# Moving sixteen small column products behind a norm wait, and unread products in TensorE's waits, in a two-layer transformer trunk

## The chip, the cores and the metric

The kernel runs on one core of one Trainium2 chip. The metric is the device time of one execution in microseconds; the time of a kernel is the median of its runs. A core has TensorE (PE, with its weight loads shown apart as PEld), VectorE (DVE), ScalarE (ACT), GpSimd (POOL) and SyncE (SP), each with a queue of its own that works in order, and semaphores between them.

## The reference

A trunk of two layers works on 256 tokens of width 1024, in float32. For each layer a condition vector c gives a modulation, and the change touches how one part of it is computed:

```
mod = silu(c) @ ada_w[i] + ada_b[i]                     # 6 x 1024
sh1, sc1, g1, sh2, sc2, g2 = split(mod, 6)
h = rmsnorm(x, norm_g[i,0]) * (1 + sc1) + sh1
proj = h @ w_in[i]                                      # attention heads + mLSTM heads
mixed = concat(attention(proj), mlstm(proj))
y = mixed @ w_out[i]                                    # the output projection
x = x + g1 * rmsnorm(y, norm_g[i,1])
h = rmsnorm(x, norm_g[i,2]) * (1 + sc2) + sh2
y = swiglu(h)            if i == 0                      # dense, 3584 wide
y = top-2-of-8 experts   if i == 1
x = x + g2 * rmsnorm(y, norm_g[i,3])
```

## The kernel before, in words

**Tiles.** The 256 tokens are two tiles of 128 partitions (NT = 2). All large products are float32 split by hand in a high and a low part: ScalarE copies a weight quarter of 128x1024 to w_hi (L525), VectorE subtracts to w_lo (L877), and TensorE forms three products hi*hi, hi*lo and lo*hi (function `three`, L1387 to L1389). Weights stream from HBM on SP's queue into 14 slots of `raw`, in the order of a list (`PLAN`); a slot comes free when `raw_used` has counted its quarter. Four slots hold split quarters, and `w_used` frees them.

**Order of the stages.** First the layer-0 modulation, then per layer: `mixer(l)` with 28 quarters of the input projection, the attention and mLSTM work beside it, and the output projection in eight quarters: four (`OUT_FIRST`) that need the attention half of the mixed rows, four (`OUT_LAST`) that need the mLSTM half. After layer 0's mixer comes the dense FFN in 84 quarters, after layer 1's mixer the router and eight experts of 84 quarters each.

**Around the change.** In TensorE's `mixer(l)` (L1619), behind `OUT_FIRST`, `turn_half` (L1415) turns the mLSTM half with transposes through the identity (L1422). In layer 0 `ada_reduce(6..9)` follows at once. Each call of it is four products with one moving column (function `columns`, L1446; `mm` is L1392), which sum an accumulated piece of the modulation over partitions and so give 4 columns of sh2 or sc2. They go into PSUM bank 6. Sixteen products are 32 records of the trace, since a float32 product that isn't split by hand shows as two. Then come the `OUT_LAST` quarters, tile 0 first (its end raises `y_first`), then tile 1. Their outputs are in banks 4 and 5 for tile 0 and 2 and 3 for tile 1.

**The norm between.** ScalarE's and VectorE's `between_layers` (L549, L1032) follow for each tile: square sum of y (L545), root (L539), reciprocal (L892), y times gain and gate (L1024), the residual add (L1027), square sum of x, root, reciprocal, and xn (L897), which raises `xn_ready`. In layer 0 they also split the FFN's first three quarters. TensorE's `turn` (L1400) transposes xn of tile 0, then waits for xn of tile 1 and transposes that, into banks 0, 1, 6 and 7 (`SIDES`). `split_turned` (L583 on ScalarE, L902 on VectorE) applies scale and shift (L595, from modA and modcol), copies to hT_hi (L598) and subtracts to hT_lo (L907), bank by bank. The first FFN quarter in layer 0, or the 24 router products `small_rows(2)` (L1456) in layer 1, waits for the second of the four hT_lo; those for the later banks wait for the third and fourth.

**What the modulation waits for.** In layer 0 VectorE adds the bias to the new columns (`mod_columns`, L953) and forms modA (`mod_scale`, L959) before `between_layers`, which raises `ada_taken` to 7. ScalarE's `split_turned` and TensorE's `turn` wait for this 7. The accumulators of three of the four pieces lie in `grow[:, 1]` and `grow[:, 2]`, which GpSimd's `gate_row_loads` (L457) fill again once `x_added` is 2.

```
for i in range(NT):                                  # TensorE, mixer(l)
    for n, q in OUT_LAST:
        ...
    if i == 0:
        ins.then_inc(sem("y_first"), 1)
if l == 0:
    pe.wait_ge(sem("ada_taken"), 7)
turn("xn_ready", (4 * l + 3, 4 * l + 4), SIDES)
```

Of the kernel before, what the change touches and what calls it, by code (L numbers as in the profile page):

```python
# [172 lines left out]
def trunk(nc, x, c, rel_bias, ada_w, ada_b, norm_g, w_in, gate_b, conv_w, conv_b, lam_vec, attn_norm_g,  # L173
          mlstm_norm_g, w_out, ffn_w1, ffn_w3, ffn_w2, router_w, moe_w1, moe_w3, moe_w2, tables, out):
    with ExitStack() as ctx:
# [5 lines left out]
        def sem(name):  # L181
            if name not in sems:
                sems[name] = ctx.enter_context(nc.semaphore(name))
            return sems[name]
# [11 lines left out]
        K = sb("K", [P, 1024])  # L196
# [86 lines left out]
        PS = ctx.enter_context(nc.psum_tensor("PS", [P, 8, 512], F32))  # L283
# [163 lines left out]
        @block.gpsimd  # L447
        def _(pool):

            pool.dma_start(lamc[0:N_BUCKETS, 4:4 + H], rel_bias).then_inc(sem("rel_loaded"), 16)  # L450
            gw_load(pool, 0)
            pool.dma_start(lamrow, lam_vec.rearrange("l f d -> (l f) d").partition_broadcast(P)
                           ).then_inc(sem("lam_loaded"), 16)
            pool.dma_start(gbias[:], gate_b.rearrange("l t h -> (t h) l"), allow_slow_non_contiguous=True
                           ).then_inc(sem("gbias_loaded"), 16)

            def gate_row_loads(l, sub, g, n):  # L457

                at = (2 + 3 * sub) * D
                pool.dma_start(grow[:, g, :], ada_b[l, at:at + D].partition_broadcast(P)  # L460
                               ).then_inc(sem(f"grow_loaded{2 * l + sub}"), 16)
                pool.dma_start(ngb[:, n, :], norm_g[l, 1 + 2 * sub, :].partition_broadcast(P)
                               ).then_inc(sem(f"grow_loaded{2 * l + sub}"), 16)

            pool.dma_start(tokens, tables[:, 1536:1538]).then_inc(sem("tokens_loaded"), 16)

            pool.wait_ge(sem("bias_rows_copied"), 1)
            pool.dma_start(scratch[:, :, :].rearrange("h p n -> p h n"), brows).then_inc(sem("bias_stored"), 16)
            pool.wait_ge(sem("bias_stored"), 16)
            for h in range(H):  # L470
                skew = bass.AP(scratch, h * P * 384 + P - 1, [[383, P], [1, S]])
                pool.dma_start(biasT[:, h, :], skew).then_inc(sem("bias_loaded"), 16)

            pool.wait_ge(sem("ada_taken"), 4)
            gate_row_loads(0, 0, 0, 3)
            pool.wait_ge(sem("gw_split"), 1)
            gw_load(pool, 1)

            def stabilisers(l):

                pool.wait_ge(sem("gate_ready"), l + 1)
                pool.dma_start(stab_rows[l], grows[0:H, 3, :]).then_inc(sem("stab_stored"), 16)
                pool.wait_ge(sem("stab_stored"), 16 * (l + 1))
                pool.dma_start(decays[:, :, 0:S], stab_rows[l].partition_broadcast(P)).then_inc(sem("stab_loaded"), 16)

            stabilisers(0)
            pool.wait_ge(sem("x_added"), 2)
            gate_row_loads(0, 1, 1, 0)
            gate_row_loads(1, 0, 0, 1)
            gate_row_loads(1, 1, 2, 3)  # L490

            pool.wait_ge(sem("gw_split"), 2)
            gw_load(pool, 2)
            stabilisers(1)

            for i in range(NT):
                pool.wait_ge(sem("xn_ready"), 7 + i)
                pool.dma_start(xn_rows[i * P:(i + 1) * P, :], xn[:, i, :]).then_inc(sem("rows_stored"), 16)
            pool.wait_ge(sem("rows_stored"), 16 * NT)
            for n in range(NE):  # L500
                pool.wait_ge(sem("slots_ready"), n + 1)
                pool.indirect_dma_start(xr, None, xn_rows[:, :], bass.IndirectOffsetOnAxis(ap=slot_tok, axis=0)
                                        ).then_inc(sem("rows_fetched"), 16)
# [361 lines left out]
        def _(dve):  # L865
# [14 lines left out]
            def plan_quarter(p, q):  # L880
                lo_quarter(raw[:, RAW_AT[p, q] % RAW, :], SPLIT_AT[p, q], SPLIT_AT[p, q] + 1)
# [68 lines left out]
            def mod_columns(l, n, count, bank):  # L950

                c = slice(4 * n, 4 * (n + count))
                after(nc.vector.tensor_tensor(modcol[:, c], PS[:, bank, c],  # L953
                                              colT[:, 1, 48 * l + c.start:48 * l + c.stop], ALU.add))
# [163 lines left out]
            def mixer(l):  # L1118
# [62 lines left out]
                    plan_quarter(("out", l, n), q)  # L1181
                split_mixed(l, 1, MLSTM_TURNED)
                plan_quarter(("out", l, OUT_LAST[3][0]), OUT_LAST[3][1])
                if l == 0:
                    dve.wait_ge(sem("ada_summed"), 7)
                    mod_columns(0, 6, 4, 6)
                    mod_scale(0, 1).then_inc(sem("ada_taken"), 1)
                else:
                    split_gates(2, None)
                between_layers(l, 0, 2 * l, ("ffn", 0, 0) if l == 0 else None, OUT_BANKS)  # L1190
                split_turned()

            def extras(ps, q):
# [190 lines left out]
        def _(pe):  # L1384
# [12 lines left out]

            turned = [0]

            def turn(src_sem, counts, banks):  # L1400

                for i in range(NT):
                    pe.wait_ge(sem(src_sem), counts[i])
                    if i == 0 and turned[0]:
                        pe.wait_ge(sem("hT_lo_done"), turned[0])
                    for b in range(4):
                        for j in range(2):
                            k = 2 * b + j
                            ins = nc.tensor.transpose(PS[:, banks[b], j * S + i * P:j * S + (i + 1) * P],
                                                      xn[:, i, k * P:(k + 1) * P], ident)  # L1410
                        if i == NT - 1:
                            ins.then_inc(sem("turned"), 1)
                turned[0] += 4
# [22 lines left out]
            def ada_reduce(n):  # L1436

                pe.wait_ge(sem("raw_used"), RAW_AT[("ada", 0, n), 3] + 1)
                acc = early_acc(n)
                if n // 2 == 2:  # L1440
                    if n == 5:
                        pe.wait_ge(sem("ada_taken"), 5)
                    return mm(PS[:, PROBS_BANK, :], ones, acc)
                return columns(acc, PS[:, 5 if n < 4 else 6, 4 * n:4 * n + 4])

            def columns(acc, dst):  # L1446
                for j in range(4):
# [171 lines left out]
            def mixer(l):  # L1619
                for s in range(4 * len(W_IN)):  # L1620
                    n, q = divmod(s, 4)
                    if q == 0:
                        piece_free(l, n)
                    b = 2 * (n % 2)
                    w = SPLIT_AT[("in", l, n), q]
                    pe.wait_ge(sem("raw_used"), RAW_AT[("in", l, n), q] + 1)
                    if n == 0:
                        split_ready(q)
                    if W_IN[n][0] in FEATURE_MAJOR:
                        ins = feature_quarter(w, q, b)  # L1630
                    else:
                        ins = token_quarter(w, q, (b, b + 1))
                    ins.then_inc(sem("w_used"), 1)
                    beside(l, s)

                for n, q in OUT_FIRST:
                    pe.wait_ge(sem("raw_used"), RAW_AT[("out", l, n), q] + 1)
                    half_ready(q)
                    if (n, q) == (1, 0):
                        pe.wait_ge(sem("den_taken"), l + 1)  # L1640
                    token_quarter(SPLIT_AT[("out", l, n), q], q, [OUT_BANKS[i][n] for i in range(NT)]).then_inc(sem("w_used"), 1)
                turn_half("mixed_ready", l, 1, MLSTM_TURNED)
                if l == 0:
                    for n in range(6, 10):
                        ins = ada_reduce(n)
                    ins.then_inc(sem("ada_summed"), 1)
                for i in range(NT):
                    for n, q in OUT_LAST:
                        pe.wait_ge(sem("raw_used"), RAW_AT[("out", l, n), q] + 1)
                        half_ready(q)  # L1650
                        ins = token_quarter(SPLIT_AT[("out", l, n), q], q, [OUT_BANKS[j][n] for j in range(NT)], [i])
                        if i == NT - 1:
                            ins.then_inc(sem("w_used"), 1)
                    if i == 0:
                        ins.then_inc(sem("y_first"), 1)
                if l == 0:
                    pe.wait_ge(sem("ada_taken"), 7)
                turn("xn_ready", (4 * l + 3, 4 * l + 4), SIDES)

            def hidden_quarter(ps, q, tile=None):  # L1660

# [180 lines left out]
```

## Time and profile before

| | |
|---|---|
| median of 3 runs | 1636.75 us (1632.74 to 1638.09) |
| the profiled execution, its own time | 1633.56 us |
| its span, first to last instruction | 1631.8 us |
| mean granted TensorE clock | 0.969 of full |
| PE busy | 1536.1 us (94%) |
| DVE busy | 1383.3 us (85%) |
| ACT busy | 1128.2 us (69%) |
| chain that ended last | PE 80%, DVE 11%, ACT 5%, issue 3% |

The span is 1.8 us shorter than the execution's own time. A granted clock of 1.00 is 2.4 GHz and one of 0.50 is 1.2 GHz. Times in rows count from the start of the span. In the chain of waits a matmul is shown by its share of the chain (the distance to the next), while the timeline shows its whole duration, which overlaps the next one's.

### The profile page before, as it was taken

The numbers are of one execution on the slowest core, as the hardware profiler recorded it, in microseconds if no ns is written. First come the engines' busy times: TensorE is split into PE (matmuls) and PEld (weight loads), VectorE is DVE, ScalarE is ACT, GpSimd is POOL, SyncE is SP. The second block draws the span as 40 slices with busy tenths as digits, with TensorE's granted clock in tenths as the row PEclk, the third lists the DMA queues.
The fourth block names the chain that finished last, engine by engine and source line by source line (L and its number), as shares of the span: only waits on it lengthen the run. The fifth ranks groups of instructions, "written<-read, shape, count | busy, mean of one in ns | idle before, by whom it ended". The sixth has DMA issues, their size and how long they took to land.

```text
span 1631.8 us, 23369 instructions
## 1 busy us (share of the span) xinstructions
PE 1536.1 (94%) x7413; PEld 1278.6 (78%) x7413; DVE 1383.3 (85%) x1625; ACT 1128.2 (69%) x1422; POOL 29.4 (2%) x38
## 2 busy tenths in 40 slices
PE   3888899999999976999999999999999999999996
PEld 2787777888798765888888888888888888888884
DVE  6898677888666755989989989999999999999997
ACT  2565554444456656788788788788888788888785
POOL 1000000000000000000000000000000000000000
PEclk8899889999989997999999999999999999999998
DMA  9986388999734435999999999999999999999980
GB/s 348 383 287 194 110 306 296 323 336 331 248 105 156 142 103 182 359 367 373 360 367 371 361 369 369 360 369 368 365 367 367 363 371 364 361 373 367 363 328 27
DMA packets 224812, 500.13 MB, mean 306 GB/s; under 512 B 16594, under 2 KB 16852, under 8 KB 224756
## 3 DMA queue, kind: packets, MB, share of 16 engines
q1 hardware_dynamic: 219360, 485.55, 83.4%
q0 software_dynamic: 3600, 12.17, 1.9%
q10 hardware_dynamic: 1796, 1.71, 0.3%
q8 instruction: 30, 0.49, 0.1%
q14 instruction: 26, 0.21, 0.0%
HBM read 496.47 MB, written 2.89 MB: 306 GB/s over the span
## 4 chain that ended last, share of the span: by engine, by line
PE 80%; DVE 11%; ACT 5%; issue 3%; DMA 1%; DVEq 0%; ACTq 0%; SPq 0%
PE PS L1387 25%; PE PS L1389 24%; PE PS L1388 24%; PE PS L1392 4%; DVE w_lo L877 4%; PE PS L1698 2%; ACT w_hi L525 2%; DVE area L937 1%; DMA raw<-in_ada_w 1%; DVE grow L937 1%; DVE area L979 1%; DVE hT_lo L1318 1%; ACT L525 1%; ACT xn L545 1%; DVE area L1024 0%
## 5 line engine op out<-in xcount | busy, mean ns | idle before, releaser
L877 DVE TENSOR_TENSOR w_lo<-raw,w_hi 128x1024 fp32r<-128x1024 f32 x604 | 723.4, 1221 | 121.9 <-ACT w_hi L525 107.1
L525 ACT ACTIVATE w_hi<-raw 128x1024 fp32r<-128x1024 f32 x604 | 626.6, 1057 | 251.8 <-PE PS L1389 245.8
L1387 PE MATMUL PS<-w_hi,hT_hi 128*128 128x512 f32 x1280 | 511.1, 399 | 23.4 <-DVE area L979 8.2
L1389 PE MATMUL PS<-w_hi,hT_lo 128*128 128x512 f32 x1280 | 503.0, 393 | 0.0
L1388 PE MATMUL PS<-w_lo,hT_hi 128*128 128x512 f32 x1280 | 502.7, 393 | 0.0
L1387 PEld LDWEIGHTS PS<-w_hi,hT_hi 128*128 128x128 f32 x1280 | 243.4, 190 | 80.2 <-DVE w_lo L877 13.4
L1389 PEld LDWEIGHTS PS<-w_hi,hT_lo 128*128 128x128 f32 x1280 | 242.8, 190 | 52.1
L1388 PEld LDWEIGHTS PS<-w_lo,hT_hi 128*128 128x128 f32 x1280 | 243.8, 191 | 49.3 <-issue 0.2
L877 DVE TENSOR_TENSOR w_lo<-area,w_hi 128x1024 fp32r<-128x1024 f32 x224 | 265.9, 1220 | 17.0 <-ACT w_hi L525 11.8
L525 ACT ACTIVATE w_hi<-area 128x1024 fp32r<-128x1024 f32 x224 | 233.2, 1061 | 31.0 <-PE PS L1389 30.8
L1387 PE MATMUL PS<-w_hi,sT_hi 128*128 128x512 f32 x560 | 222.6, 398 | 0.9 <-DVE sT_lo L1204 0.9
L1389 PE MATMUL PS<-w_hi,sT_lo 128*128 128x512 f32 x560 | 218.5, 390 | 0.0
L1388 PE MATMUL PS<-w_lo,sT_hi 128*128 128x512 f32 x560 | 217.7, 389 | 0.0
L1389 PEld LDWEIGHTS PS<-w_hi,sT_lo 128*128 128x128 f32 x560 | 105.1, 188 | 22.6
L1387 PEld LDWEIGHTS PS<-w_hi,sT_hi 128*128 128x128 f32 x560 | 105.2, 188 | 21.6 <-issue 1.7
L1388 PEld LDWEIGHTS PS<-w_lo,sT_hi 128*128 128x128 f32 x560 | 105.3, 188 | 20.4
L937 DVE SCALAR_TENSOR_TENSOR area<-raw,cact,area 128x512 f32<-128x512 f32 x140 | 104.9, 749 | 8.6 <-DMA raw<-in_ada_w 5.5
L780 ACT ACTIVATE sT_hi<-PS 128x512 fp32r<-128x512 f32 x70 | 41.2, 599 | 58.5 <-PE PS L1698 58.5
L1387 PE MATMUL PS<-hT_hi,w_hi 128*128 128x256 f32 x256 | 76.4, 298 | 5.3 <-DVE hT_lo L907 5.3
L1388 PE MATMUL PS<-hT_lo,w_hi 128*128 128x256 f32 x256 | 73.6, 288 | 0.0
L1389 PE MATMUL PS<-hT_hi,w_lo 128*128 128x256 f32 x256 | 73.6, 287 | 0.0
L1387 PEld LDWEIGHTS PS<-hT_hi,w_hi 128*128 128x128 f32 x256 | 50.3, 197 | 9.0 <-issue 8.7
(212 smaller groups left out, 1105.2 us busy)
## 6 DMA issues: line engine op xcount, KB each, us to landing
raw<-in_moe_w SPq DMA_DIRECT2D x448, 512.0 KB, 5.4
area<-in_moe_w SPq DMA_DIRECT2D x224, 512.0 KB, 5.6
raw<-in_ada_w SPq DMA_DIRECT2D x96, 512.0 KB, 5.9
raw<-in_ffn_w SPq DMA_DIRECT2D x84, 512.0 KB, 5.0
raw<-in_w_in SPq DMA_DIRECT2D x56, 512.0 KB, 5.4
raw<-in_w_out SPq DMA_DIRECT2D x16, 512.0 KB, 3.4
grow<-in_ada_b POOLq DMA_DIRECT2D x4, 512.0 KB, 7.7
area<-in_norm_g POOLq DMA_DIRECT2D x4, 512.0 KB, 9.0
```

Of the source, the lines that this page charges most:

```text
L525: nc.scalar.activation(w_hi[:, w % SPLIT, :], src, ACT.Copy).then_inc(sem("hi_ready"), 1)
L545: after(nc.scalar.activation(junk, src, ACT.Square, accum_out=small[:, i:i + 1]))
L780: ins = nc.scalar.activation(sT_hi[:, :, ps.turned_cols(ch, b)], PS[:, ps.turn_bank(b), :].rearrange("p (a b) -> p a b", a=4), ACT.Copy)
L877: nc.vector.tensor_tensor(w_lo[:, w % SPLIT, :], src, w_hi[:, w % SPLIT, :], ALU.subtract).then_inc(sem("raw_used"), 1)
L937: ins = nc.vector.scalar_tensor_tensor(acc, v[:, j, :], cact[:, k:k + 1], acc, ALU.mult, ALU.add)
L979: ins = nc.vector.scalar_tensor_tensor(qk[:, n, tap:S], psv[:, 0:S - tap], wt, qk[:, n, tap:S], ALU.mult, ALU.add)
L1318: nc.vector.scalar_tensor_tensor(ye_lo, PS[:, 4:6, :].rearrange("p n (a b) -> p (n a) b", b=P), gcur[:, 2:3], ye_hi, ALU.mult, ALU.subtrac ...
L1387: nc.tensor.matmul(dst, a_hi, b_hi, start=start, stop=False, skip_group_check=True)
L1388: nc.tensor.matmul(dst, a_hi, b_lo, start=False, stop=False, skip_group_check=True)
L1389: return nc.tensor.matmul(dst, a_lo, b_hi, start=False, stop=stop, skip_group_check=True)
L1392: return nc.tensor.matmul(dst, a, b, start=start, stop=stop, skip_group_check=True)
L1698: ins = nc.tensor.transpose(PS[:, ps.turn_bank(b), f * P:(f + 1) * P], hidden[:, b, f * P:(f + 1) * P], ident)
```

## The change

It does four things.

1. In layer 0 the 16 column products leave their place ahead of `OUT_LAST` and run inside `turn`, behind the transposes of tile 0 and ahead of TensorE's wait for xn of tile 1 (new argument `meanwhile`). They write bank 5 instead of 6. VectorE takes them behind `between_layers`.
2. In layer 1 TensorE runs four unread products in that same place: `keep_busy(4)`, each the identity against 512 columns of the constants, float32, into bank 4.
3. In both layers two more such products follow the transposes of tile 1: `keep_busy(2)`.
4. TensorE's wait for `ada_taken` 7 moves behind `turn`, and GpSimd waits for it ahead of its gate row loads.

```diff
@@ gpsimd
             pool.wait_ge(sem("x_added"), 2)
+            pool.wait_ge(sem("ada_taken"), 7)
             gate_row_loads(0, 1, 1, 0)
@@ vector, mixer(l)
                 plan_quarter(("out", l, OUT_LAST[3][0]), OUT_LAST[3][1])
+                if l == 1:
+                    split_gates(2, None)
+                between_layers(l, 0, 2 * l, ("ffn", 0, 0) if l == 0 else None, OUT_BANKS)
                 if l == 0:
                     dve.wait_ge(sem("ada_summed"), 7)
-                    mod_columns(0, 6, 4, 6)
+                    mod_columns(0, 6, 4, 5)
                     mod_scale(0, 1).then_inc(sem("ada_taken"), 1)
-                else:
-                    split_gates(2, None)
-                between_layers(l, 0, 2 * l, ("ffn", 0, 0) if l == 0 else None, OUT_BANKS)
                 split_turned()
@@ tensor
+            def keep_busy(n):
+                for _ in range(n):
+                    mm(PS[:, 4, :], ident, K[:, 0:512])
+
-            def turn(src_sem, counts, banks):
+            def turn(src_sem, counts, banks, meanwhile=None):
                 for i in range(NT):
+                    if i == 1 and meanwhile is not None:
+                        meanwhile()
                     pe.wait_ge(sem(src_sem), counts[i])
@@ tensor, ada_reduce
-                return columns(acc, PS[:, 5 if n < 4 else 6, 4 * n:4 * n + 4])
+                return columns(acc, PS[:, 5, 4 * n:4 * n + 4])
@@ tensor, mixer(l)
                 turn_half("mixed_ready", l, 1, MLSTM_TURNED)
-                if l == 0:
-                    for n in range(6, 10):
-                        ins = ada_reduce(n)
-                    ins.then_inc(sem("ada_summed"), 1)
                 for i in range(NT):
                     ...
+                def meanwhile():
+                    if l:
+                        return keep_busy(4)
+                    for n in range(6, 10):
+                        ins = ada_reduce(n)
+                    ins.then_inc(sem("ada_summed"), 1)
+
+                turn("xn_ready", (4 * l + 3, 4 * l + 4), SIDES, meanwhile)
                 if l == 0:
                     pe.wait_ge(sem("ada_taken"), 7)
-                turn("xn_ready", (4 * l + 3, 4 * l + 4), SIDES)
+                keep_busy(2)
```

## Rows read from the trace of the kernel before

**Rows 1.** The page, the span in 40 slices: TensorE's granted clock in tenths.
```profile
PEclk8899889999989997999999999999999999999998
```

**Rows 2.** All that TensorE's matmuls waited for in the dense FFN (212 to 452 us): us, times, longest.
```profile
PE PS L1387 <- DVE sT_lo L1204: 3.5, 2, 2.7
```

**Rows 3.** Waits inside the experts (650 to 1620 us).
```profile
ACT w_hi L525 <- PE PS L1389: 112.1, 320, 2.2
```

**Rows 4.** The chain of waits in layer 0: start us, us on the chain, what.
```profile
177.37 0.88 PE PS L1422 x8
178.24 3.47 PE PS L1392 x32
181.71 0.34 PE PS L1387
...
188.96 1.12 ACT xn L545 x2
```

**Rows 5.** The same chain at the same place of layer 1.
```profile
588.41 0.67 PE PS L1422 x6
...
591.00 0.47 PE PS L1387
...
596.74 1.12 ACT xn L545 x2
```

**Rows 6.** Stretches of layer 0: us, busy of PE, PEld, DVE, ACT, POOL, clock, DMA share, GB/s.
```profile
178.20:181.60 3.40, 3.40 (x34) 3.40 (x32) 2.65 (x5) 2.38 (x5) 0.00 (x0) 1.00 0.67 249
...
182.10:185.70 3.60, 3.60 (x10) 2.84 (x9) 0.02 (x1) 0.00 (x0) 0.00 (x0) 0.53 0.49 146
...
196.80:202.30 5.50, 0.06 (x2) 0.02 (x1) 4.91 (x7) 2.55 (x5) 2.27 (x4) 0.72 0.57 185
...
207.20:212.60 5.40, 5.40 (x13) 4.29 (x14) 2.61 (x3) 3.15 (x6) 0.00 (x0) 0.50 0.95 385
```

**Rows 7.** Timeline of layer 0: modA today, and the transposes of tile 0.
```profile
181.96 0.17 DVE L959 SCALAR_TENSOR_TENSOR modA<-modcol,colT 128x8 f32<-128x8 f32 x1
...
195.78 1.06 PE L1409 MATMUL PS<-K,xn 128*128 128x128 f32 x8 [1.42 <-issue]
```

**Rows 8.** The chain of waits in layer 0 from xn of tile 1 on.
```profile
201.48 0.76 DVE xn L897
...
202.29 0.70 PE PS L1409 x2
...
203.06 1.03 ACT area L595 x2
...
207.19 0.77 PE PS L1387
```

**Rows 9.** A stretch of later column products, behind the dense FFN.
```profile
456.00:462.70 6.70, 6.70 (x33) 6.70 (x34) 3.81 (x5) 1.45 (x3) 0.00 (x0) 0.50 0.50 154
```

**Rows 10.** Timeline: weight loads of float32 products with 512 moving columns.
```profile
467.94 0.34 PEld L1392 LDWEIGHTS PS<-area,K 128*128 128x128 f32 x1 [0.52 <-issue]
...
468.80 0.22 PEld L1392 LDWEIGHTS PS<-area,K 128*128 128x128 f32 x1 [0.52 <-issue]
469.26 0.19 PEld L1392 LDWEIGHTS PS<-area,K 128*128 128x128 f32 x1 [0.24 <-issue]
```

**Rows 11.** Timeline of layer 1: transposes of both tiles, first and last router product.
```profile
603.58 1.09 PE L1409 MATMUL PS<-K,xn 128*128 128x128 f32 x8 [1.44 <-DVE xn L897]
...
609.20 1.97 PE L1409 MATMUL PS<-K,xn 128*128 128x128 f32 x8 [4.52 <-DVE xn L897]
...
614.10 0.37 PE L1387 MATMUL PS<-hT_hi,gw_hi 128*8 128x256 f32 x1 [2.93 <-DVE hT_lo L907]
...
616.40 0.69 DVE L907 TENSOR_TENSOR hT_lo<-area,hT_hi 128x512 fp32r<-128x512 f32 x1 [0.88 <-ACT hT_hi L598]
...
618.97 0.32 PE L1389 MATMUL PS<-hT_hi,gw_lo 128*8 128x256 f32 x1
```

**Rows 12.** A stretch of layer 1's router products.
```profile
614.10:617.00 2.90, 2.90 (x14) 1.79 (x15) 1.29 (x2) 2.82 (x6) 0.00 (x0) 0.50 0.01 3
```

## The prediction

> **What bounds the kernel now.** I read the page first, for TensorE's granted clock over the span: it is at nine tenths or more from the seventeenth slice to the last but one, and lower in slices 1, 2, 5, 6, 12 and 16 of 40.8 us each, where the mixers and the norms are [rows 1]. Then I read who waits for whom in the two long stages. In the dense FFN TensorE's matmuls wait 3.5 us in 240 [rows 2], and in the experts it is ScalarE that waits for TensorE, with no wait for a weight load among the longest [rows 3]. So the long stages run at TensorE's pace, and a microsecond saved ahead of them should arrive at the end. What the change touches are two short stretches, where I read the chain of waits, once for each layer, since layer 1 runs the same code without the column products and so is a control that the trace itself holds.
>
> In layer 0 the transposes of the mLSTM half start at 177.37, the 32 records of column products take 3.47, and the norm of tile 0 starts at 188.96: 11.59 us [rows 4]. In layer 1 the same way takes 596.74 - 588.41 = 8.33 us [rows 5]. The difference, 3.26 us, has two parts. The first `OUT_LAST` product starts 181.71 - 177.37 = 4.34 after the transposes in layer 0 and 591.00 - 588.41 = 2.59 in layer 1, so 1.75 is order: part of the columns lies beside the wait for hT_lo, the rest in front of the weights. The remaining 1.51 is clock: it was full while the columns ran and 0.53 in the 3.6 us of dense products behind them [rows 6].
>
> The second half of each stretch is a chain through ScalarE and VectorE: in layer 0 from 188.96 to the first FFN product at 207.19, which is 18.23 us [rows 4, 8]. TensorE mostly idles. Its clock falls there (0.72 over 196.8 to 202.3) and the first 5.4 us of FFN products run at 0.50, 13 records in a time that holds 24 at the other level [rows 6]. At 0.43 us a record in place of 0.227 this costs 13 x 0.2 = 2.6 us. In layer 1 the 24 router products run at 0.50 too [rows 12].
>
> **Part 1, the columns leave their place: -3.3 us.** With them gone layer 0 should look like layer 1: 8.33 in place of 11.59. The order part, 1.75, is sure. The clock part, 1.5, I count as well, since layer 1 passes this place without a dip [rows 5], but a dip there may come by chance of timing; the ends are 1.7 and 3.3.
>
> **Part 2, the columns in their new place: 0 us.** They start behind tile 0's transposes, which end at 196.84, and xn of tile 1 ends at 202.24 [rows 7, 8]: 5.4 us of room, which moves as a whole by part 1. At full clock the 32 records take 3.47 [rows 4]. At half clock a record took 6.70 / 33 = 0.20 [rows 9], so 32 take 6.5, 1.1 more than the room. The clock before fell within the gap, late enough that most of the columns would be done: I take 0 and keep +1.1 as the end. VectorE now adds the columns behind xn of tile 1: two instructions of 0.17 and two turns of a semaphore [rows 7], near 0.4 us, so ready at about 202.24 + 0.42 = 202.66, while ScalarE starts on the first turned bank at 203.06 [rows 8]. Covered with 0.4 to spare; if the spare goes, ScalarE's L595 is late by what is missing, and with it every later bank. Ahead of the norm VectorE loses the same two instructions, where it waited for ScalarE anyway.
>
> **Part 3, GpSimd's wait: 0 us.** `x_added` 2 comes with the end of L1027, just ahead of the 201.48 of xn [rows 8], and `ada_taken` 7 now about 1.5 us behind it, but both some 3.3 earlier than before. Behind it stand four small issues into `grow` and the gains, whose first reader is the end of the dense FFN, over 200 us later.
>
> **Part 4, two unread products behind the turn in layer 0: -1.1 us.** What one costs is read from the weight loads of another float32 product with 512 columns: records start 0.86 apart (467.94 to 468.80) and then 0.46 apart (468.80 to 469.26), as the clock returns [rows 10]. So a product of two records costs 1.7 us at half and 0.86 to 0.92 at full clock, and two cost 3.4 or 1.7 to 1.8. Tile 1's transposes start at 202.29 [rows 8]; their twin in layer 1 took 1.97 [rows 11], eight at 0.21 and the overlap of the last, so the next product could start near 204.0, and the first FFN product starts at 207.19 [rows 8]: a hole of 3.2. At half clock the two overrun it by 0.2; at full they fit. For that price TensorE streams without a hole from the turn on. Before, the clock came back 5.4 us after the dense products began. If it comes back as long after the stream begins, and the stream now begins with the unread products, 3.4 us sooner, some 2.0 to 2.2 us of FFN products stay at half rate: 5 of 13 records, a loss of 1.0 in place of 2.6. That the clock returns behind such products the trace shows once: it did so in the middle of the float32 sums at 468.8 [rows 10]. So -1.6 + 0.2, taken as -1.1 with allowance for where the return falls; ends -2.6 (no low product left) and +0.5.
>
> The Trainium skill ("TensorE: Matmul & The Clock Gate", Back-to-back issue gap) gives an issue gap of N/2.4 + 2.5 ns for the fast clock, 216 ns for 512 columns. By that rule taken for each product the two would take 0.4 us, nothing could overrun, and the sum would be 0.2 lower; the trace disagrees for float32, where a product of 512 columns took two records of 0.46.
>
> **Part 5, six unread products in layer 1: -1.4 us.** The first four start behind tile 0's transposes (603.58 + 1.09 = 604.67) and have until 609.20 [rows 11], 4.5 us. At full clock they take 4 x 0.86 = 3.4 and fit with 1.1 left; at half they take 6.8 and tile 1's turn is 2.3 late. Tile 0's eight transposes took 1.09 and tile 1's 1.97 [rows 11], so the clock fell between them; with products from 604.67 on, the hole in dense work shrinks to the 2.5 us from 602.14 (603.58 less 1.44 idle), and I take full. Then the two behind the turn need 1.7 of the 3 us up to 614.10, and the router products find a full clock. Today 24 of them take 618.97 + 0.32 - 614.10 = 5.2 us, 0.21 each [rows 11, 12]. At twice the rate they are bound by hT_lo instead: the last six wait for the one that ends at 617.09 [rows 11], and end near 617.9, 1.4 sooner. The first pair of transposes also takes 0.35 and not 0.70 [rows 8], 0.3 more for the chain. I take -1.4 of the -1.7; ends -1.7 and +2.3.
>
> **Sum.** -3.3 + 0 + 0 - 1.1 - 1.4 = -5.8 us, from an own time of 1633.56 (span 1631.8 and 1.8 around it) to 1627.8. The profiled execution is 3.2 below the median of 1636.75, so the same step from the median gives **1631.0 us**. A measurement of this kernel can tell about 0.3% from no change, 4.9 us here: the forecast, 0.35%, lies just beyond.
>
> **Rivals.**
> *A, only the order counts.* The columns leave (-1.7 to -3.3) and the unread products bring nothing: the clock dips at another place near by, or falls all the same. For it: the clock fell right behind the column products before [rows 6], and layer 0's wait is still filled with just these. Against it: rows 10. Time 1636.75 - 2.6 = 1634.1. Chance 0.27.
> *B, all of it.* No low clock in front of the FFN: -3.3 - 2.6 - 1.7 = -7.6, so 1629.2. Chance 0.14.
> *C, the filler stands in the way.* The mechanism is the half clock while TensorE works through its filler. It issues in order, so the turn of tile 1 and the first real products queue behind it: columns +1.1, layer 1's four products +2.3, the pairs +0.2 and, behind a late turn, up to 0.5; with 1.7 saved by order, -1.7 + 1.1 + 2.3 + 0.7 = +2.4, so 1639.2. It decides if the clock falls at the beginning of the gap: the columns overrun once fewer than about 5 in 32 ran at full rate, layer 1's four products once over 1.1 us of the 4.5 is lost. Chance 0.10; the change is then slower, though by less than 0.3% unless dips elsewhere add to it.
> *D, given back later.* The FFN or the experts end no sooner because weights or VectorE bound them: 1636.8. Against it: rows 2 and 3. Chance 0.07.
> The forecast has 0.42.
>
> **How the numbers follow.** Dips of the clock at other stalls (six slices show them [rows 1]) cost up to 1.5 us each, as after the columns, and every shift of the work can add or remove one, so each case carries about 1.5 to either side. The forecast case spans 1629 to 1633, B reaches to 1627, A to 1636. The range 1627.0 to 1636.0 leaves out C and part of D, in all under 0.2. Faster by over 0.3% (below 1631.8) is 0.36 of the forecast's 0.42, B's 0.14 and 0.04 of A: 0.54. Slower by over 0.3% (above 1641.7) is a quarter of C and a little of D: 0.04. The rest, 0.42, lies between.
>
> **What would show it.** Part 1: y of tile 0 is ready 8.3 us behind the start of the mLSTM turn in layer 0, and no stretch at 0.5 follows. Part 2: the 32 column records end before xn of tile 1, and ScalarE's first L595 still waits for the transposes, not for modA. Part 4: fewer than 13 FFN records at 0.43 us spacing, and the first starts at most 0.2 late against the last L907 it waits for. Part 5: the router products 0.11 apart and their end 3.5 us behind the first, while tile 1's transposes still wait for xn. It is wrong if TensorE's unread products end behind xn of tile 1 or behind the second hT_lo, if the half-rate stretches are as long as before, or if the FFN and the experts take longer by what the front has saved.

## The result and the profile after

The changed kernel takes 1626.35 us in the median of 5 runs (1623.94 to 1626.56), beside 1633.82 us of the kernel before (5 runs, 1632.13 to 1638.09). The medians lie 7.5 us apart, where 5.8 was forecast, and 1626.35 is 0.65 us below the range. The ratio of the two kernels, estimated from their runs and not the quotient of these medians, is 0.9946 with an interval of 0.9928 to 0.9964, which is 8.8 us (5.9 to 11.8).

Some words come again below. The turn of a tile is its eight transposes in front of the FFN or the router; the mLSTM turn is the transposes of the mLSTM half, and a hidden turn those of the FFN's hidden rows. The filler is what TensorE runs between the turns of tile 0 and tile 1: the 32 column records in layer 0, the four unread products in layer 1. The pair is the two unread products behind the turn of tile 1. A dip is a stretch in which TensorE works at the granted clock 0.50. The kernel after has one to nine more lines than the kernel before, so L1389 there is L1390 here.

Chain of waits after, layer 0 (its lines answer to [rows 4, 8]):

```profile
178.29 0.67 PE PS L1431 x6
...
186.64 1.12 ACT xn L546 x2
...
199.16 0.76 DVE xn L898
...
199.97 1.97 PE PS L1418 x8
201.94 3.30 PE PS L1393 x4
```

The norm starts 186.64 - 178.29 = 8.35 us behind the mLSTM turn, where it took 11.59. Behind xn the chain now runs through TensorE itself: the eight transposes, then the unread pair, then the FFN. The same stretch in the timeline (filler, the new modA, ScalarE's first use of it, the pair, the first FFN products):

```profile
194.34 2.74 PE L1393 MATMUL PS<-K,grow 128*128 128x1 f32 x24
...
196.94 1.03 PE L1393 MATMUL PS<-K,area 128*128 128x1 f32 x8
...
200.04 0.17 DVE L960 SCALAR_TENSOR_TENSOR modA<-modcol,colT 128x8 f32<-128x8 f32 x1
200.75 1.02 ACT L596 ACTIVATE area<-PS,modcol,modA 128x256 f32<-128x256 f32 x2 [1.82 <-PE PS L1418]
...
201.74 3.50 PE L1393 MATMUL PS<-K 128*128 128x512 f32 x4
...
204.87 0.60 PE L1388 MATMUL PS<-w_hi,hT_hi 128*128 128x512 f32 x1
205.31 0.40 PE L1389 MATMUL PS<-w_lo,hT_hi 128*128 128x512 f32 x1
```

The columns end near 198.0, 2 us ahead of the end of xn of tile 1. modA is ready at 200.21, half a microsecond before ScalarE needs it, and ScalarE's idle time still ends with the transposes. The second FFN record starts 0.44 behind the first, and the next at 0.23: one record at half clock, where there were thirteen [rows 6]. Stretches after (columns as in [rows 6]):

```profile
196.70:199.00 2.30, 1.27 (x12) 1.18 (x11) 1.98 (x3) 1.44 (x3) 0.00 (x0) 0.82 0.40 152
...
201.00:203.50 2.50, 2.50 (x8) 1.46 (x7) 0.69 (x1) 2.44 (x6) 2.50 (x6) 0.50 0.87 271
203.50:206.00 2.50, 2.50 (x8) 1.27 (x6) 1.08 (x2) 2.47 (x6) 0.39 (x1) 0.70 0.93 206
206.00:210.00 4.00, 4.00 (x19) 3.34 (x18) 2.86 (x4) 3.10 (x5) 0.00 (x0) 1.00 1.02 406
```

The clock fell behind the columns and came back near 205, about 3.3 us after the pair had begun. Layer 1, timeline of TensorE (answers to [rows 11]):

```profile
596.06 1.09 PE L1418 MATMUL PS<-K,xn 128*128 128x128 f32 x8 [1.44 <-DVE xn L898]
596.99 3.60 PE L1393 MATMUL PS<-K 128*128 128x512 f32 x8
601.68 1.09 PE L1418 MATMUL PS<-K,xn 128*128 128x128 f32 x8 [1.09 <-DVE xn L898]
602.61 1.88 PE L1393 MATMUL PS<-K 128*128 128x512 f32 x4
...
606.33 0.28 PE L1388 MATMUL PS<-hT_hi,gw_hi 128*8 128x256 f32 x1 [1.84 <-DVE hT_lo L908]
...
609.38 0.28 PE L1388 MATMUL PS<-hT_hi,gw_hi 128*8 128x256 f32 x1 [0.71 <-DVE hT_lo L908]
```

Both turns take 1.09 (1.09 and 1.97 before). The four products are eight records here; they end at 600.59, 1.1 ahead of the turn of tile 1. The router products now catch up with VectorE: the last six wait for the fourth hT_lo. Before, that hT_lo was done at 617.1 and the last router product started at 618.97.

The table cuts profiled executions at the first record of the same work. Each number is a distance between two such starts in us (S8 runs to the end of the span). The instructions inside a row's stretch are the same in all kernels except where the change or the experiment touches them. The dense FFN between S4 and S5 and the experts between S7 and S8 have no row. b1 and b2 are further profiles of the kernel before, e5 and e13 of the kernel after.

| stretch | before | b1 | b2 | after | e5 | e13 |
|---|---|---|---|---|---|---|
| S0 start to mLSTM turn, layer 0 | 177.20 | 177.72 | 177.73 | 178.13 | 177.59 | 177.43 |
| S1 to the turn of tile 0 | 18.57 | 18.54 | 16.94 | 15.28 | 15.25 | 15.26 |
| S2 to the first FFN product | 11.41 | 11.41 | 11.41 | 11.46 | 11.46 | 11.45 |
| S3 to the first hidden turn | 35.41 | 35.18 | 35.06 | 32.86 | 32.75 | 32.73 |
| S4 to the second hidden turn | 27.14 | 27.17 | 27.16 | 27.15 | 27.18 | 25.58 |
| S5 end of FFN to mixer(1) | 31.37 | 31.36 | 31.43 | 30.64 | 30.81 | 30.87 |
| S6 mixer(1) to its mLSTM turn | 118.54 | 118.53 | 116.84 | 116.61 | 116.56 | 116.58 |
| S7 to the last router product | 30.71 | 30.66 | 29.74 | 29.23 | 29.22 | 29.23 |
| S8 last expert product to end | 18.13 | 18.15 | 19.38 | 19.41 | 19.34 | 19.30 |

The change touches S1, S2, S3 and S7. From before to after they give -3.29, +0.05, -2.55 and -1.48, in all -7.3. The rest of the span's -7.2 lies where the instructions are the same: S0 +0.93, S4 and S5 -0.7, S6 -1.93, the experts +0.5 and S8 +1.28. They nearly cancel in this pair. S5 and S6 also vary among kernels that are the same up to there: in e8, S5 is 31.36 and S6 118.50. S8 isn't so loose. It is 1.1 to 1.3 longer in all ten profiles of kernels that have both pairs (after, e5, e13 and the seven experiments that keep them), as in b2, and short in before, b1 and the four experiments that lack one pair or both. What differs is the clock of TensorE's last eight records, behind a wait for VectorE that all have. Stretch of before, then of after:

```profile
1611.40:1616.00 4.60, 2.62 (x12) 1.85 (x10) 1.47 (x2) 1.11 (x1) 0.00 (x0) 1.00 0.01 2
...
1607.90:1611.30 3.40, 3.25 (x8) 2.49 (x8) 1.23 (x2) 1.49 (x2) 0.00 (x0) 0.50 0.03 7
```

From the last router product to the end the profiles took 1012.8, 1012.6 and 1015.6 us before, and 1014.6, 1014.3 and 1014.3 after. With S7 added, layer 1 from its mLSTM turn to the end took 1043.5, 1043.3 and 1045.4 before, and 1043.8, 1043.6 and 1043.5 after. So what S7 gains doesn't show at the end, except against b2.

### The profile page after: what moved, and what is told of

It is laid out like the page before. It is cut to its first block, busy times and chain, and to the rows that moved or that the text cites. A ratio compares the mean times of both kernels' runs of the same rounds, so it can differ in the third digit from the quotient of the medians.

```text
span 1624.6 us, 23402 instructions
## 1 busy us (share of the span) xinstructions
PE 1535.9 (95%) x7429; PEld 1276.0 (79%) x7429; DVE 1383.6 (85%) x1625; ACT 1128.3 (69%) x1422; POOL 29.1 (2%) x38
## 4 chain that ended last, share of the span: by engine, by line
PE 79%; DVE 12%; ACT 5%; issue 3%; DMA 1%; DVEq 0%; ACTq 0%; SPq 0%
PE PS L1388 24%; PE PS L1390 24%; PE PS L1389 24%; PE PS L1393 4%; DVE w_lo L878 4%; PE PS L1712 2%; ACT w_hi L526 2%; DVE area L938 1%; DVE grow L938 1%; DMA raw<-in_ada_w 1%; DVE area L980 1%; DVE hT_lo L1319 1%; ACT L526 1%; ACT xn L546 1%; DVE area L1025 0%
## 5 line engine op out<-in xcount | busy, mean ns | idle before, releaser
L1390 PE MATMUL PS<-w_hi,hT_lo 128*128 128x512 f32 x1280 | 501.7, 392 | 0.0
L1389 PE MATMUL PS<-w_lo,hT_hi 128*128 128x512 f32 x1280 | 501.0, 391 | 0.0
L1390 PEld LDWEIGHTS PS<-w_hi,hT_lo 128*128 128x128 f32 x1280 | 241.7, 189 | 51.5
L878 DVE TENSOR_TENSOR w_lo<-area,w_hi 128x1024 fp32r<-128x1024 f32 x224 | 266.1, 1221 | 16.9 <-ACT w_hi L526 11.8
L1389 PEld LDWEIGHTS PS<-w_lo,hT_hi 128*128 128x128 f32 x1280 | 242.0, 189 | 48.9 <-issue 0.2
L1390 PE MATMUL PS<-w_hi,sT_lo 128*128 128x512 f32 x560 | 218.5, 390 | 0.0
L1389 PE MATMUL PS<-w_lo,sT_hi 128*128 128x512 f32 x560 | 217.7, 389 | 0.0
L1390 PEld LDWEIGHTS PS<-w_hi,sT_lo 128*128 128x128 f32 x560 | 105.1, 188 | 22.6
L1389 PEld LDWEIGHTS PS<-w_lo,sT_hi 128*128 128x128 f32 x560 | 105.4, 188 | 20.4
L1389 PE MATMUL PS<-hT_lo,w_hi 128*128 128x256 f32 x256 | 73.4, 287 | 0.0
L1390 PE MATMUL PS<-hT_hi,w_lo 128*128 128x256 f32 x256 | 73.4, 287 | 0.0
```

What stands on the lines that cost most here:

```text
L878: nc.vector.tensor_tensor(w_lo[:, w % SPLIT, :], src, w_hi[:, w % SPLIT, :], ALU.subtract).then_inc(sem("raw_used"), 1)
L1389: nc.tensor.matmul(dst, a_hi, b_lo, start=False, stop=False, skip_group_check=True)
L1390: return nc.tensor.matmul(dst, a_lo, b_hi, start=False, stop=stop, skip_group_check=True)
```

## The experiments

Medians are set beside runs of the kernel before on the same chip in the same set.

### e1_order_only and e3_fillers_only: the change cut in two

e1 leaves out all unread products. e3 keeps them and puts the columns back in their old place, in bank 6.

e1:

```diff
                     if l:
-                        return keep_busy(4)
+                        return
@@
-                keep_busy(2)
```

e3 (shown in part), in which `keep_busy(4)` of layer 1, `keep_busy(2)` and GpSimd's wait are left of the change, and VectorE's `mod_columns` and TensorE's wait for it stand as before:

```diff
                 turn_half("mixed_ready", l, 1, MLSTM_TURNED)
+                if l == 0:
+                    for n in range(6, 10):
+                        ins = ada_reduce(n)
+                    ins.then_inc(sem("ada_summed"), 1)
```

> The kernel after without any unread product: only the move of the columns is left. My theory (the step of 7.5 us is 3.3 from the move, about 2.5 from the pair in layer 0 and about 1.5 from the six in layer 1): 3.3 us faster than before, and in the trace y of tile 0 is ready 8.35 us behind the mLSTM turn in layer 0, 3 to 5 us of FFN products run at half clock behind the norm, and layer 1's router products run at 0.21 us each. Rival (the products bring nothing, the move and chance made the whole step): 6 to 7.5 us faster than before, level with the kernel after.

> The unread products alone: the columns stand at their old place ahead of OUT_LAST, all six and two unread products are in. My theory: 4 us faster than before (2.5 + 1.5), and 3.3 slower than the kernel after; layer 0 shows 11.6 us (9.9 if no dip of the clock follows the columns) from the mLSTM turn to the norm. Rival (the products bring nothing): level with before within 1 us.

e1: 1628.61 us (12 runs) beside 1632.57 (29 runs), ratio 0.9976 (0.9964 to 0.9989), 4.0 us faster. e3: 1629.61 (12 runs), 0.9982 (0.9971 to 0.9993), 3.0 us faster. Neither interval reaches 1, so both halves are real. Together they make 7.0, where 3.3 and 4 were expected. The rival that the products bring nothing falls. In e1's profile S1 is 15.25 like after, S3 34.19 and S7 30.73. Stretches of e1 in front of the FFN and at the router:

```profile
204.40:207.40 3.00, 2.96 (x7) 2.41 (x8) 1.34 (x2) 2.94 (x6) 0.00 (x0) 0.50 0.97 321
...
608.50:613.40 4.90, 4.89 (x24) 2.96 (x24) 1.38 (x2) 3.50 (x6) 0.00 (x0) 0.50 0.17 26
```

Only the first 3 us of the FFN's products run at half clock here, not the 5.4 of [rows 6], with no unread product to shorten it. So the time from the first FFN product to the return of the clock isn't fixed, and it doesn't take a pair to shorten it. In e3 the columns run ahead of `OUT_LAST`, and the dense products behind them are at full clock. Chain of waits, then stretches:

```profile
178.67 3.47 PE PS L1393 x32
```

```profile
181.80:185.20 3.40, 3.40 (x18) 2.87 (x18) 0.72 (x3) 0.00 (x0) 0.00 (x0) 1.00 0.52 150
```

S1 is 16.94, so the order is worth 16.94 - 15.26 = 1.7 and the dip of [rows 6] the other 1.6.

### b1_before_again and b2_before_again: the kernel before, twice more

> The kernel before, unchanged, for a second profile. My theory (every execution of the same instructions carries its own half-rate stretches, and the first profile of before had an unlucky one in front of the FFN): the stretch from the mLSTM turn of layer 0 to y of tile 0 is 11.6 or, without the dip, 10.0 us, and the first 35.4 us of the FFN come out between 34.1 and 35.4. Rival (the dips are the program's own): both stretches as in the first profile within 0.1 us.

> The kernel before once more, the same expectation: with two more profiles it shows how far the same stretches vary without any change.

1633.61 and 1632.60 us. b1 repeats the first profile, dip by dip (S1 18.54, S6 118.53). b2 has no dip behind the columns (S1 16.94), none in mixer(1) (S6 116.84), a shorter one at the router (S7 29.74) and one more at the end (S8 19.38). Stretch of b2 behind the columns:

```profile
181.90:186.00 4.10, 4.10 (x21) 3.45 (x21) 0.72 (x3) 0.00 (x0) 0.00 (x0) 1.00 0.47 135
```

The two profiles are of one kernel on one chip. So neither theory holds whole: the dips aren't the program's own, nor are they new in each execution. S3, 35.1 to 35.4 in all three, varies less than I expected.

### e2_pairs_only, e4_no_pairs, e9_pair_layer0, e11_pair_layer1: which product pays

e2 is as e1, but `keep_busy(2)` stays. e4 leaves out `keep_busy(2)` alone:

```diff
-                keep_busy(2)
```

e9 (e11 has `l == 1` in its place), with the four of layer 1 out as in e1:

```diff
-                keep_busy(2)
+                if l == 0:
+                    keep_busy(2)
```

> The kernel after without layer 1's four products behind tile 0's transposes; both pairs behind the turn stay. My theory: 5.8 us or more faster than before (3.3 + 2.5, and 0 to 1 of layer 1's 1.5, since the pair there now starts at half clock, takes 3.4 us and ends where the second hT_lo comes, and the router products behind it get the full clock only in part). Rival (the four hold the clock and the pair is worthless in layer 1): the same 5.8, with all 24 router products at 0.21 us. Rival (the pairs bring nothing): 3.3 faster.

> The kernel after without both pairs behind the turn; layer 1's four stay. My theory: 3.3 to 4 us faster than before: the pair of layer 0 carried 2.5, and layer 1's four alone leave a hole of about 6 us in dense work ahead of the router products, in which the clock falls, so that they run at 0.21 us again and only the turn itself may be quicker. Rival (the four are what counts in layer 1): 4.8 faster, router products at 0.11 us.

> The kernel after with unread products in layer 0's pair only. My theory (the pair in front of the FFN saves 1.3 us against the move alone): 5.3 us faster than before, the FFN from its first product to its first hidden transposes 32.8 us and not 34.2. Rival (the gain of the pairs is all in layer 1): 4.0 faster.

> The kernel after with unread products in layer 1's pair only. My theory (the pair in front of the router products saves 1.2 us against the move alone): 5.2 us faster than before, the way from layer 1's mLSTM turn to the last router product 29.5 us and not 30.7. Rival (the gain of the pairs is all in layer 0): 4.0 faster.

| | product pairs | the four | median, us | ratio to before (interval) | S3 | S7 |
|---|---|---|---|---|---|---|
| e1 | none | no | 1628.61 | 0.9976 (0.9964 to 0.9989) | 34.19 | 30.73 |
| e4 | none | yes | 1629.46 | 0.9979 (0.9970 to 0.9989) | 34.13 | 30.23 |
| e9 | layer 0 | no | 1627.13 | 0.9954 (0.9937 to 0.9971) | 32.89 | 30.58 |
| e11 | layer 1 | no | 1628.15 | 0.9971 (0.9956 to 0.9987) | 35.33 | 29.49 |
| e2 | both | no | 1626.20 | 0.9960 (0.9944 to 0.9976) | 32.74 | 29.49 |
| e5 | both | yes | 1626.85 | 0.9971 (0.9961 to 0.9982) | 32.75 | 29.22 |

e1, e2 and e4 are of one set, e9 and e11 of another, e5 of a third. Against before of its own set e2 is 6.4 us faster (5.8 or more was expected), e4 3.1 (3.3 to 4), e9 6.5 (5.3) and e11 5.5 (5.2).

S3 falls in two groups: 32.7 to 32.9 with the pair of layer 0, and 34.1 to 35.4 without it, in profiles of before as well. The pair of layer 0 is worth 1.3 at the least and 2.6 at the most: four of the six profiles without it lie at 35.1 to 35.4. S7 is 29.5 with the pair of layer 1 alone and 29.2 with the four as well. Without any product it was 30.6 to 30.7 in four profiles, but 29.74 in b2. So the pair of layer 1 gains 1.2 or 0.3, by which of these it is set beside. The four add 0.3; alone they give 0.5 against e1, which b2's spread covers. In the medians the four can't be seen at all, and e9, with no product in layer 1, is as far under before as the whole change (5.7 to 7.5). e11 beside e1 speaks for the pair of layer 1, though in another set. Whether layer 1's products shorten the kernel isn't settled. In e11, without the pair of layer 0, the first FFN products are at half clock for as long as in the first profile, though the columns are moved (stretch of e11):

```profile
204.20:209.70 5.50, 5.50 (x13) 4.34 (x14) 2.61 (x3) 3.12 (x6) 0.00 (x0) 0.50 1.02 370
```

How the pair works alone in layer 1 is seen in e2. Timeline:

```profile
602.86 3.62 PE L1393 MATMUL PS<-K 128*128 128x512 f32 x4
```

And the stretches of e2:

```profile
604.60:606.80 2.20, 2.20 (x6) 0.75 (x5) 0.76 (x2) 2.17 (x5) 0.00 (x0) 0.50 0.00 0
606.80:609.60 2.80, 2.50 (x22) 1.69 (x21) 1.32 (x2) 2.73 (x4) 0.00 (x0) 1.00 0.01 3
```

It starts at half clock, and the first router product follows at 606.0, 0.2 behind the second hT_lo. The clock is back at 606.8, and 21 of the 24 router products run at 0.12. Then hT_lo bounds them. With the pair alone the full clock came in time for nearly all of them. With the four alone (e4) the turn is quick, but the clock is down from 603 on, and the router products are slow:

```profile
600.00:603.00 3.00, 1.09 (x8) 0.85 (x8) 0.74 (x1) 1.65 (x4) 0.54 (x1) 1.00 0.29 119
...
606.00:609.80 3.80, 3.80 (x20) 2.34 (x18) 1.38 (x2) 2.97 (x5) 0.00 (x0) 0.50 0.10 12
```

### e8_overfill: filler longer than the wait

```diff
-                        return keep_busy(4)
+                        return keep_busy(8)
```

> The kernel after with eight unread products in place of four behind tile 0's transposes in layer 1: at full clock they take 6.9 us of the 4.8 that are there. My theory (TensorE works in order, so filler that is too long stands in front of the turn): tile 1's transposes start 2.1 us late, the clock is full throughout, 2.0 us slower than the kernel after. Rival (a late turn is covered by ScalarE's or VectorE's work): level with after.

Its timeline: sixteen records to 605.39, and only then the turn of tile 1, at full clock throughout.

```profile
598.52 7.03 PE L1393 MATMUL PS<-K 128*128 128x512 f32 x16
...
605.39 1.04 PE L1418 MATMUL PS<-K,xn 128*128 128x128 f32 x8
```

S7 is 31.38, 2.15 longer than after, as expected. The median is 1627.29 us (10 runs), only 0.4 above e5's 1626.85 in the same set, and the profiled execution was the slowest of the ten (1631.34). The stretch shows the price of a filler that is too long; the medians don't, and why isn't settled.

### e6_mixed_fill and e12_mixed_again: columns and products mixed

```diff
                     for n in range(6, 10):
                         ins = ada_reduce(n)
+                        if n in (6, 8):
+                            keep_busy(1)
```

> The kernel after with two unread products more in layer 0, one behind the first and one behind the third of the four column pieces. The filler then takes 3.5 + 1.7 = 5.2 us of 5.6 if the clock is full. My theory (one-column products alone let the clock fall, float32 products of 512 columns hold it): no stretch at half clock between 194 and 210 us, tile 1's transposes take 1.1 and not 1.97 us, FFN products start 0.3 earlier, 0.5 to 0.9 us faster than the kernel after. Rival (the clock falls all the same): the filler overruns xn of tile 1 and the kernel is 0.5 to 2 us slower than after.

> The mixed filler of e6 unchanged, in a fresh set. My theory (the loss is the placing of half-rate stretches behind it, which a version has for itself because each starts its work at nearly the same place against the clock): again 1.5 to 2.5 us slower than the kernel after, with its own stretch 0.3 us shorter and the loss in stretches whose instructions are the same. Rival (it was chance of that set): level with after or 0.3 faster.

In e6's profile the clock holds through the filler and the turn, S2 is 11.21 (11.46 after), and not one FFN product is slow:

```profile
192.60:199.10 6.50, 6.28 (x44) 5.24 (x44) 5.97 (x8) 3.61 (x7) 0.00 (x0) 1.00 0.52 161
...
558.40:561.80 3.40, 3.40 (x10) 2.74 (x9) 0.56 (x1) 0.00 (x0) 0.00 (x0) 0.50 0.51 168
```

These are stretches; the second line is a dip in mixer(1), in code that e6 doesn't touch, worth 1.9 us (S6 118.48). The median of e6 was 1629.16 us (11 runs), 2.3 above e5 in its set. I took this for a lasting property of where that version's dips fall. e12, the same kernel in a fresh set, took 1627.06 (6 runs, 0.9950, 0.9933 to 0.9967), beside 1626.66 for e13: the loss didn't come back in the median. This profile has the dip in mixer(1) again (S6 118.50), but it is of the slowest of the six runs (1631.08), so it neither clears nor charges that dip; what made e6's median stays open. The local gain didn't come back either: in e12's profile the clock fell at the end of the filler and S2 was 12.19, 0.7 longer. The expectation fell on both counts, and the rival, level with after, stands.

### e7_late_fill: the same idea in the late columns

Behind the dense FFN 64 records of column products run while the norm works, and end some 2 us behind xn of tile 1. Two unread products (bank 5) go in among them.

```diff
             for n in (0, 1, 2, 3, 6, 7, 8, 9):
                 ins = columns(acc1[:, LATE_PLACE[1, n], :], PS[:, 4, 4 * n:4 * n + 4])
+                if n in (2, 7):
+                    keep_busy(1, 5)
```

> The kernel after with two unread products among the 64 records of late column products behind the dense FFN, where TensorE today takes 10.4 us at mostly half clock and ends 2.2 us behind xn of tile 1. My theory: with the clock held the 64 records and 2 products take 6.9 + 1.8 = 8.7 us, the turn starts 1.7 earlier and runs at full clock, and the first L596 of ScalarE comes 2.5 to 3 us earlier: 2.5 us faster than the kernel after. Rival (the clock falls all the same): the two products cost 1.7 to 3.4 us on the path, so slower than after by that.

Timeline of TensorE in e7:

```profile
447.10 2.73 PE L1393 MATMUL PS<-K,area 128*128 128x1 f32 x24
449.70 1.16 PE L1393 MATMUL PS<-K 128*128 128x512 f32 x2
450.66 5.11 PE L1393 MATMUL PS<-K,area 128*128 128x1 f32 x24
455.63 2.06 PE L1393 MATMUL PS<-K 128*128 128x512 f32 x2
457.48 3.41 PE L1393 MATMUL PS<-K,area 128*128 128x1 f32 x16
```

24 records take 2.73 and the next 24 take 5.11: the clock fell all the same, and the two products cost 1.0 and 1.85 us on the path. S5 is 33.99 for 30.64 after, and the median 1630.59 (11 runs, 0.9989, 0.9977 to 1.0001), 3.7 above e5. The rival was right, and its 1.7 to 3.4 a little low.

### e5_after_again, e13_after_third, e14_shifted: the size of the whole

> The kernel after once more, unchanged, beside the variants, since one execution carries chance dips of the clock worth 1.3 to 1.6 us each. My theory, from the variants so far (move 3.3 to 4, pairs 2.4, the four in layer 1 near 0.3): 6.5 us faster than before in the median. Rival (the first comparison was right as it stood): 7.5 to 8.8 faster.

> The kernel after unchanged, in the same fresh set. Theory: 5.7 to 7.5 us faster than before, between the two medians so far. Rival (its advantage came from one set): under 5 us.

e5: 1626.85 us (8 runs), 5.7 under before's 1632.56; e13: 1626.66 (6 runs), 6.9 under 1633.53, ratio 0.9954 (0.9940 to 0.9967). I had expected 6.5 for the first and 5.7 to 7.5 for the second. The three comparisons of one pair of kernels give 7.5, 5.7 and 6.9 by the medians, and 8.8, 4.7 and 7.5 by the ratios (e5's is 0.9971, 0.9961 to 0.9982). e14 doubles the pair of layer 0:

```diff
-                keep_busy(2)
+                keep_busy(2 if l else 4)
```

> The kernel after with four unread products in place of two behind the turn in layer 0, so 1.7 us more filler in front of the FFN at full clock and up to 3.4 at half. If times simply add, 1.7 to 3 us slower than after in its own stretch and in the median alike. My theory: the stretch in front of the FFN is 1.7 to 3 longer, but the median differs from that by 1 us or more in either direction, since every later stall falls elsewhere against the clock.

Stretch of e14 in front of the FFN:

```profile
203.00:206.40 3.40, 3.40 (x7) 1.26 (x7) 1.62 (x3) 3.34 (x7) 0.98 (x2) 0.71 1.00 248
```

Its S2 is 12.93, 1.5 longer, S3 33.07, 0.3 longer, but the median 1627.22 (6 runs, 0.9950, 0.9935 to 0.9965) is only 0.6 above e13. As expected, it doesn't follow the stretch, though the reason given, stalls that fall elsewhere against the clock, isn't shown. The same dips come and go elsewhere. One at 242.4 to 246.0, first in the profile of after:

```profile
242.40:246.00 3.60, 3.60 (x10) 2.82 (x9) 0.67 (x1) 0.00 (x0) 0.00 (x0) 0.53 0.85 278
```

And in that of e13, where the clock holds:

```profile
242.40:246.00 3.60, 3.60 (x18) 2.96 (x17) 1.24 (x2) 1.06 (x1) 0.00 (x0) 1.00 0.67 203
```

That one dip is S4's 27.15 against 25.58.

## Why the prediction was right or wrong, point by point

**The number.** The forecast was 4.65 us too high: 2.9 from its anchor and 1.7 from its step. The step was 5.8 by forecast and 5.7, 6.9 and 7.5 by measurement. I set it against 1636.75, the median of three runs, though the profiled execution on which every term rested took 1633.56. The kernel before came out at 1633.82 over five runs and at 1632.6 to 1633.6 in the later sets. The profile's own sum, 1627.8, would have been 1.4 off, and a range moved down with it would have held the measurement. The width of the range allowed for the terms and for dips elsewhere, and not for a median of three runs that stood 3 us high.

**Part 1, -3.3.** Right in mechanism, and in size as far as the first profile goes: 3.29, and 8.35 us for the forecast 8.33. The order part measured 1.7 (e3, b2). The clock part measured 1.6 where the dip was there, in two of three profiles of before, and not in e3's; that the profile I worked from had it was chance. That the way is free of a dip once the columns are gone held in every profile with them moved (15.25 to 15.28).

**Part 2, 0.** Right: columns 2 us ahead of xn, modA 0.5 ahead of ScalarE. Part 3 the same: GpSimd's loads began at 200.8 and nothing waited for them.

**Part 4, -1.1.** The step that failed beside the anchor, and the term of the sum that was mis-sized most: 2.55 in the first pair of profiles. The overrun was 0.05 and not 0.2 (S2). The prediction let the clock come back 5.4 us after the stream begins, as in the one stretch it had, and began the stream with the pair. It came back 3.3 us behind the start of the pair, so that one FFN record was slow and not five, and TensorE had been working without a hole since the turn at 199.97. Nor is the distance fixed: with no product in front it was 3.0 in e1 and 5.5 in e11. So the pair saved 2.55 beside before and 2.5 beside e11, but 1.3 beside e1 and e4. The stated ends, -2.6 and +0.5, held it.

**The pair's price.** In the chain after, the pair took 3.30 us from the turn to the FFN, mostly at half clock, and 1.88 at full in layer 1, where 3.4 and 1.7 to 1.8 were forecast. By the fast-clock rule of the Trainium skill ("TensorE: Matmul & The Clock Gate", Back-to-back issue gap), taken for each product, an estimate for the pair is 0.4; the trace disagrees with its 1.88.

**Part 5, -1.4.** Right in size in its own stretch, 1.48, and half wrong in its reasoning. I had the four products carry it by keeping the clock from falling. The pair alone gives 1.2 with the clock low at its start (e2), the four alone 0.5 (e4). But the forecast took it that a microsecond saved here arrives at the end, and in the profiles the experts and S8 were longer by 1.8. That the whole span still fell by 7.2 in this pair is luck: the dip of mixer(1), -1.93, and S5, -0.7, which no term held, made up for it.

**The rivals.** A (only the order counts) falls by e3, which gains 3.0 without the order. C (filler in the way) didn't happen, but e8 shows its mechanism in the stretch, +2.15. D (given back later) falls for layer 0, since the dense FFN from its second hidden turn to its last product took 182.1 us in all profiles, but not for layer 1: what S7 gains is given back by dips in the experts and at the end (1014.3 to 1014.6 after, 1012.6, 1012.8 and 1015.6 before), though not for the reason D names. Whether the products bring these dips about isn't shown. B's -7.6 is nearest to the first measurement, and its picture, no low clock at all in front of the FFN, isn't what the trace shows.

## What to carry to other kernels

Look for the second instance of a stretch in the same trace: layer 1 without the columns foretold layer 0 to 0.02 us, because both were free of a dip. Put small products that feed nothing urgent into a wait of TensorE that is longer than they are; here they took 3.5 us of 5.6 at full clock, and at half clock they wouldn't have fitted. Put unread products only right in front of dense work, for no longer than the wait. In layer 0 a pair paid 1.3 to 2.6 us. In layer 1 a pair paid 0.3 to 1.2 and four further ones 0.3 in their stretch, which the end of the kernel doesn't show. Two on the path cost 3. Follow a gain to the end of the kernel in several profiles before you count it. Set a sum against the same execution that its terms come from, and before trusting a difference of a microsecond compare stretches with equal instructions in several profiles.

## What the runs showed of the hardware

TensorE can be busy without a gap and still be slowed. Behind the dense FFN the clock fell among the 64 one-column records at 100% busy (0.50 over the whole of [rows 9]; in e7, 24 records in 2.73 us and then 24 in 5.11). It fell behind the 32 records in their old place in two of four profiles (before and b1, not b2 and e3). It stayed full in e6's filler with two 512-column products mixed in, fell at the end of the same filler in e12, and in e7 the same number in twice the columns didn't hold it. The same kernel on the same chip shows half-rate stretches at one of a few places or not: b1 and b2 differ by 1.6 in S1, 1.7 in S6 and 1.2 in S8. Over all kernels S4 takes 25.6, 27.2 or 28.5, S6 116.6 to 116.9 or 118.5, S8 18.1 or 19.3 to 19.5. The 19 runs of the kernel after spread over 1623.8 to 1628.7 us. Of the 1.74 us between the profiled executions of e5 and e13, S4 holds 1.6; the other runs have no profile. What places the dips in an execution isn't shown.
